# Scan blocks of the S5 branch moved one place earlier beside the attention heads, and one gate product moved behind them

## What was changed

Scan block 7 leaves attention step 0 and stands ahead of the values projection; blocks 8 to 13 stand in steps 0 to 5, steps 6 and 7 have none, block 14 has its inputs in step 8, and block 15 has them behind the first output product. Gate product 7 moves from step 8 to the place ahead of output product 6, its sigmoid is taken straight from its PSUM tile, and its weight panel moves behind the third `ym` panel in the stream. The output parts of the scan blocks move with them: block 5 ahead of the values projection, 6 to 13 in steps 0 to 7, 14 behind output product 4, 15 ahead of output product 7. On VectorE the blocks 14 and 15 stand ahead of the first and the second multiplication of the output products; on ScalarE the tables of block 14 stand behind the copy of step 8's values, those of block 15 behind seven sigmoids.

```diff
--- before.py
+++ after.py
@@ -159,8 +159,8 @@
 
 
 
-GM_FIRST = 6
-GM_AT = {**{h: h for h in range(GM_FIRST)}, 8: 7}
+GM_FIRST, GM_LAST = 6, 7
+S5_AT = {**{h: 8 + h for h in range(6)}, 8: 14}
 
 
 def psum_order():
@@ -195,6 +195,8 @@
             s5_out(2 + h // 3)
     for c in range(4):
         add("kn", c, "act")
+    s5_in(7)
+    s5_out(5)
     for t in range(NT):
         add("v", t, "act")
     for h in range(H1 + 2):
@@ -203,21 +205,25 @@
                 add("s", 4 * h + qt, "act")
         if h >= 2:
             add("o", h - 2, "act")
-        if h < H1:
-            s5_in(7 + h)
-        if h in GM_AT:
-            add("gm", GM_AT[h], "act")
+        if h < GM_FIRST:
+            add("gm", h, "act")
+        if h in S5_AT:
+            s5_in(S5_AT[h])
         if 1 <= h <= H1:
             for qt in range(NT):
                 add("pt", 4 * (h - 1) + qt, "act" if qt % 2 else "dve")
-        if h == H1:
+        if h < H1:
+            s5_out(6 + h)
+    for m in range(KD):
+        if m == 6:
+            add("gm", GM_LAST, "act")
+        if m == 7:
+            s5_out(15)
+        add("ym", m, "dve")
+        if m == 0:
             s5_in(15)
-        if h <= H1:
-            s5_out(5 + h)
-    for m in range(KD):
-        add("ym", m, "dve")
-        if m in (1, 4):
-            s5_out(14 + m // 4)
+        if m == 4:
+            s5_out(14)
     for c in range(4):
         add("memT", c, "act")
     for i in range(8):
@@ -325,7 +331,7 @@
 G_UNITS = 3 * KD // 2
 Z_UNITS = 3
 F0 = G_UNITS + Z_UNITS
-SIGS = KD
+SIGS = GM_FIRST + 1
 
 
 def panel_plan():
@@ -336,8 +342,9 @@
     p += [("krope", 0, ("krope", 0)), ("gm", GM_FIRST, ("gm", GM_FIRST))]
     p += [("q", i, ("q", 4 * i + 3)) for i in range(2)]
     p += [("kn", 0, ("kn", 3)), ("v", 0, ("v", 3))]
-    p += [("gm", m, ("gm", m)) for m in GM_AT.values()]
-    p += [("ym", i, ("ym", 2 * i + 1)) for i in range(4)]
+    p += [("gm", m, ("gm", m)) for m in range(GM_FIRST)]
+    p += [("ym", i, ("ym", 2 * i + 1)) for i in range(3)]
+    p += [("gm", GM_LAST, ("gm", GM_LAST)), ("ym", 3, ("ym", 7))]
     for q in range(KD // 2):
         p += [("gs", m, ("unit", 3 * q)) for m in (2 * q, 2 * q + 1)]
         p += [("glu", m, ("unit", 3 * q + 2)) for m in (2 * q, 2 * q + 1)]
@@ -1232,29 +1241,33 @@
                         mm = nc.tensor.matmul(tile("o", g)[r, k * P:T], v_tok[:, k, 64 * g:64 * g + 64],
                                               probsT(g)[:, k, k * P:T], start=(k == 0), stop=(k == NT - 1))
                     close(mm, "o", g)
-                if h < H1:
-                    s5_in(7 + h)
-                if h in GM_AT:
-                    gm(GM_AT[h])
+                if h < GM_FIRST:
+                    gm(h)
+                if h in S5_AT:
+                    s5_in(S5_AT[h])
                 if 1 <= h <= H1:
                     g = h - 1
                     for qt in range(NT):
                         pe.wait_ge(probs_ready, 4 * g + qt + 1)
                         turn("pt", 4 * g + qt, [probs(g, qt)[:, k * P:(k + 1) * P] for k in range(qt + 1)])
-                if h == H1:
-                    s5_in(15)
-                if h <= H1:
-                    s5_out(5 + h)
+                if h < H1:
+                    s5_out(6 + h)
 
 
             for m in range(KD):
+                if m == 6:
+                    gm(GM_LAST)
+                if m == 7:
+                    s5_out(15)
                 if m % 2 == 0:
                     need("ym", m // 2)
                 if m == 0:
                     evac("o", 7)
                 product("ym", m, mcols("ym", m // 2, 4, 4 * (m % 2)), [fm(oT, k) for k in range(4)])
-                if m in (1, 4):
-                    s5_out(14 + m // 4)
+                if m == 0:
+                    s5_in(15)
+                if m == 4:
+                    s5_out(14)
 
             def g_product(n, p, w, x, kn):
                 i = PART[p]
@@ -1901,12 +1914,13 @@
                 full("kn", c)
                 nc.scalar.activation(fm(khat, 2 * c)[0:64, :], tile("kn", c)[0:64, :], ACT.Copy)
                 nc.scalar.activation(fm(khat, 2 * c + 1)[0:64, :], tile("kn", c)[64:128, :], ACT.Copy).then_inc(act_evac, 1)
+            s5_tables(7)
             for t in range(NT):
                 copy("v", t, v_tok[:, t, :], tile("v", t)[:, :])
             act.dma_start(scratch["y"][0:CAP * PITCH, :], a["zeros"].broadcast_to([CAP * PITCH, D])).then_inc(y_pad, 16)
             for h in range(H1 + 2):
-                if h <= H1:
-                    s5_tables(7 + h)
+                if h in S5_AT and h < H1:
+                    s5_tables(S5_AT[h])
                 if h < H1:
                     for qt in range(NT):
                         exp("s", 4 * h + qt, 4 * h + qt, probs(h, qt), (qt + 1) * P,
@@ -1915,8 +1929,10 @@
                     g = h - 2
                     r = slice(64 * (g % 2), 64 * (g % 2) + 64)
                     copy("o", g, fm(oT, g // 2)[r, :], tile("o", g)[r, :])
-                if h in GM_AT:
-                    copy("gm", GM_AT[h], gm_home[GM_AT[h]], tile("gm", GM_AT[h])[:, :])
+                if h < GM_FIRST:
+                    copy("gm", h, gm_home[h], tile("gm", h)[:, :])
+                if h == H1:
+                    s5_tables(S5_AT[h])
                 if 1 <= h <= H1:
                     g = h - 1
                     for qt in (1, 3):
@@ -1931,9 +1947,12 @@
                 act.wait_ge(y_ready, j + 1)
                 nc.scalar.activation(fm(yT, j), fm(yT, j), ACT.Gelu_apprx_tanh).then_inc(gelu_ready, 1)
 
-            act.wait_ge(act_evac, plan.done("gm", KD - 1))
-            for m in range(KD):
+            act.wait_ge(act_evac, plan.done("gm", GM_FIRST - 1))
+            for m in range(GM_FIRST + 1):
                 nc.scalar.activation(fm(merged, m), gm_home[m], ACT.Sigmoid).then_inc(gate_ready, 1)
+            s5_tables(15)
+            full("gm", GM_LAST)
+            nc.scalar.activation(gm_home[GM_LAST], tile("gm", GM_LAST)[:, :], ACT.Sigmoid).then_inc(act_evac, 1)
             for j in range(NT):
                 gelu(j)
 
@@ -2444,6 +2463,7 @@
                     s5_core(4 + h // 3)
                 if h == 4:
                     s5_y(0)
+            s5_core(7)
 
             def softmax_max(name, i, m, width):
 
@@ -2474,26 +2494,28 @@
                 if h < H1:
                     for qt in range(NT):
                         softmax_max("s", 4 * h + qt, 4 * h + qt, (qt + 1) * P)
-                if h < H1:
-                    s5_core(7 + h)
+                if h in S5_AT and h < H1:
+                    s5_core(S5_AT[h])
                 if 1 <= h <= H1:
                     g = h - 1
                     for qt in (0, 2):
                         turned("pt", 4 * g + qt, g, qt, (qt + 1) * P, "o" if g >= 2 else None, g - 2)
-                if h == H1:
-                    s5_core(15)
-                if h in (2, 6):
+                if h in (1, 5):
                     s5_y(1 + h // 4)
                 if h < H1:
                     softmax_scale("s", 4 * h, lambda qt: probs(h, qt))
 
             for m in range(KD):
+                if m < 2:
+                    s5_core(14 + m)
+                if m == 7:
+                    s5_y(3)
                 full("ym", m)
-                dve.wait_ge(gate_ready, m + 1)
+                if m == GM_LAST:
+                    dve.wait_ge(act_evac, plan.done("gm", m))
+                else:
+                    dve.wait_ge(gate_ready, m + 1)
                 tt(fm(merged, m), tile("ym", m)[:, :], fm(merged, m), ALU.mult).then_inc(dve_evac, 1)
-                if m == 4:
-                    dve.wait_ge(gate_ready, GM_FIRST + 1)
-                    s5_y(3)
             dve.wait_ge(dve_evac, plan.done("ym", KD - 1))
             def add_parts(n, x, kept_at, bank_of):
                 p1, u2, u3, u4 = [kept_at(i) for i in range(4)]
```

## The computation

```python
def one_block(args):                       # causal attention, per head
    s = (einsum(qn, k_nope) + einsum(qr, k_rope)) * scale
    p = softmax(where(mask, s, -inf))
    return einsum('bhqk,bkhd->bqhd', p, v)
y_mla = attn.reshape(B, S, H * V_HEAD) @ w_mla_o

bu_r = einsum('bsgh,gph->bsgp', uf, bbar_r)    # S5
bu_i = einsum('bsgh,gph->bsgp', uf, bbar_i)
_, _, xr, xi = lax.associative_scan(_complex_affine_combine, (a_r, a_i, bu_r, bu_i), axis=1)
y = einsum('bsgp,ghp->bsgh', xr, c_re) - einsum('bsgp,ghp->bsgh', xi, c_im)
y = gelu(y + d * uf)
val, gate = split(y @ w_glu, 2)
y_s5 = val * sigmoid(gate)

merged = sigmoid(g_mla) * y_mla + sigmoid(g_s5) * y_s5
return merged @ w_out
```

## Baseline

| what | us |
|---|---|
| median of 3 runs | 2031.43 (2030.95 to 2036.3) |
| profiled execution | 2030.95, its span 2029.1 |
| TensorE matmul busy | 1902.3 (94%) |
| VectorE busy | 978.5 (48%) |
| ScalarE busy | 506.6 (25%) |
| GpSimd busy | 329.2 (16%) |
| mean granted clock of TensorE | 0.985 |

### Profiler output for the unedited kernel

How to read it: one execution, slowest core, us unless ns; L and a number is a source line. 1 busy time by engine, 2 the same in 40 slices (tenths; PEclk the granted TensorE clock), 3 DMA queues, 4 the chain that set the end, 5 groups by cost and what they waited for, 6 DMA issues and landing times. The chain is left out here.

```text
span 2029.1 us, 27894 instructions
## 1 busy us (share of the span) xinstructions
PE 1902.3 (94%) x10670; PEld 1052.4 (52%) x10670; DVE 978.5 (48%) x2031; ACT 506.6 (25%) x1118; POOL 329.2 (16%) x297
## 2 busy tenths in 40 slices
PE   8999989999997999999999898999998899999997
PEld 3334436855543344444333333347745588888443
DVE  4888666734267223232222323723466455454643
ACT  2345641110310233333333332221236100000000
POOL 0554440000025301010000013400023000000000
PEclk9999999999998999999999999999999999999998
DMA  6127644213235999999999999804310122222311
GB/s 243 62 72 230 235 93 165 83 42 127 104 123 205 312 402 396 404 402 398 394 385 384 390 387 387 327 29 154 137 42 1 42 83 83 84 98 88 125 62 41
DMA packets 75743, 396.89 MB, mean 196 GB/s; under 512 B 12306, under 2 KB 12562, under 8 KB 58640
## 3 DMA queue, kind: packets, MB, share of 16 engines
q1 hardware_dynamic: 45936, 303.58, 39.6%
q10 hardware_dynamic: 16880, 58.52, 8.5%
q0 software_dynamic: 12848, 33.74, 4.5%
HBM read 374.66 MB, written 55.09 MB: 212 GB/s over the span
## 5 line engine op out<-in xcount | busy, mean ns | idle before, releaser
L2790 DVE COPY slab<-bank 32x512 f32<-32x512 f32 x124 | 80.8, 688 | 402.9 <-PE bank L1469 402.9
L1088 PE MATMUL bank<-ring,slab 128*128 128x512 f32 (+1 forms) x608 | 254.1, 577 | 6.9 <-DVE slab L2272 3.8
L1461 PE MATMUL bank<-slab 128*32 128x512 f32 x1536 | 227.8, 597 | 22.8 <-DMA ring<-w_exp_down 17.4
L1461 PE MATMUL bank<-ring,slab 128*32 128x512 f32 x1536 | 230.7, 603 | 16.1 <-DMA slab<-w_exp_down 11.7
L1469 PE MATMUL bank<-ring,slab 128*32 128x512 f32 x512 | 227.4, 597 | 0.0
L1469 PE MATMUL bank<-slab 128*32 128x512 f32 x480 | 214.2, 600 | 0.0
L1088 PEld LDWEIGHTS bank<-ring,slab 128*128 128x128 f32 x608 | 115.6, 192 | 139.0 <-issue 130.6
L3186 POOL TENSOR_TENSOR small<-small 128x1 f32<-128x1 f32 (+2 forms) x30 | 27.5, 921 | 820.3 <-DVE small L2269 820.3
L1461 PEld LDWEIGHTS bank<-slab 128*32 128x32 f32 x1536 | 69.5, 110 | 154.8 <-issue 149.1
L1088 PE MATMUL bank<-slab,ring 128*128 128x512 f32 (+1 forms) x368 | 148.2, 559 | 1.6 <-ACT slab L1824 0.9
L1461 PEld LDWEIGHTS bank<-ring,slab 128*32 128x32 f32 x1536 | 72.7, 111 | 148.1 <-issue 148.0
(11 more groups left out here) (344 smaller groups left out, 3076.1 us busy)
## 6 DMA issues: line engine op xcount, KB each, us to landing
ring<-stream SPq DMA_DIRECT2D x177, 512.0 KB, 4.5
slab<-w_exp_gu SPq DMA_DIRECT2D x32, 2048.0 KB, 24.6
ring<-w_exp_gu SPq DMA_DIRECT2D x32, 2048.0 KB, 23.6
ring<-w_exp_down SPq DMA_DIRECT2D x32, 1024.0 KB, 27.6
slab<-w_exp_down SPq DMA_DIRECT2D x32, 1024.0 KB, 27.4
y_rows<-zeros ACTq DMA_DIRECT2D x1, 24960.0 KB, 128.8
y_rows<-slab ACTq DMA_DIRECT2D x64, 384.0 KB, 10.3
gb<-rows ACTq DMA_DIRECT2D x5, 512.0 KB, 4.9
```

The costliest lines, as they stand in the source:

```text
L1088: mm = nc.tensor.matmul(dst, lhs[k], rhs[k], start=(k == 0), stop=(k == len(lhs) - 1))
L1461: mm = nc.tensor.matmul(g_bank[32 * g:32 * g + 32, :], x[:, k, 32 * g:32 * g + 32], w[:, 512 * k:512 * k + 512], start=(k == 0), stop=(k = ...
L2790: i = nc.vector.tensor_copy(ye[b % 2][32:64, 512 * half:512 * half + 512], bank[5 + half][96:128, :])
```

## A guess before measuring

The prediction took TensorE to bound attention heads 0 to 5, so only waits could go: 11.3 us removed less 4.8 us new is 6.5 us saved, from 2031.4 to 2025.2 us, range 2020.0 to 2030.5.

## Timing with the edit

Slower: a run takes 0.63% more time than it did.

| | before | after |
|---|---|---|
| median of 10 runs, us | 2033.22 (2030.12 to 2036.3) | 2044.81 (2040.02 to 2052.11) |
| ratio to before, 95% interval | 1 | 1.0063 (1.0049 to 1.0078) |
| span of the profiled execution, us | 2029.1 | 2039.2 |
| PE busy, us | 1902.3 | 1902.7 |
| mean granted clock | 0.985 | 0.986 |

The change made the kernel slower by 0.63%. TensorE does the same work; what was added is waiting. The last two rows say where: the whole loss of this trace, 11.0 us, has arisen when the last output product is done, and behind it nothing is lost. Ahead of the attention steps the changed kernel is still 0.8 us in front: the key products (`kn`), up to which TensorE's list is the same in both, start at 129.34 us before and at 128.54 us after.

The account below looks back on a forecast made before the run.

Parts of the forecast that it names:

- The failed step: Attention stage: TensorE bounds heads 0 to 5 and its work stays the same, so only waits can go.
- The removed waits: Late attention stage: waits on VectorE and ScalarE, a slowed product and a loss before the output products, 11.3 us.
- two waits on VectorE: Heads 6 and 7, where VectorE still runs a whole scan block in each: TensorE waits 2.24 and 5.16 us.
- four small ones on ScalarE: TensorE's small waits on ScalarE near the end of the attention stage, an estimated 1.2 us together.
- a product slowed by the clock: The values product behind the second wait on VectorE takes 4.33 us instead of 2.37.
- 0.73 us ahead of the first output product: End of the attention stage: 0.73 us lost there, counted among what could go.
- The new waits: End of the attention stage: waits the change would add, 4.8 us, set against the 11.3 us.
- 3 us ahead of the values of head 7: New wait there, as ScalarE builds block 14's tables (4.65 us) while the last transposes follow that block's scan inputs.
- 0.8 us ahead of the output products: New wait estimated at the end of the attention stage, 0.8 us.
- 1 us in heads 6 and 7: New wait of about 1 us there, where maxima, exponentials and scaling become a chain.
- The slower case that was named: Attention's end: close gaps halve the clock longer, output products wait for banks of blocks 14 and 15; 2038 us; slower 0.05.

## Looking back

### Why the prediction was wrong

The forecast was a gain of 6.5 us, to 2025.2 us with a range of 2020.0 to 2030.5 and 0.05 for slower; measured was a loss, 2044.81 us against 2033.22.

**Main cause.** Attention runs as a pipeline over heads, one head per step. The change also swapped two pieces of TensorE's work inside attention steps 0 to 5: the gate product (7.13 us) went ahead of the inputs of the scan block. VectorE therefore starts its block late, after some 5.0 us of idle time in a full step (2.76 us before), the copy of a transpose that stands behind the block comes late, and the fourth score tile of the next step, which takes the bank of that transpose, waits 2.24 to 2.53 us. A step went from 17.45 to 20.1 us. With that swap alone undone in the changed kernel it took 2027.22 us beside 2031.59 of the kernel before; with that swap alone put into the kernel before it took 2049.74 us beside 2031.59. With the swap left in the changed kernel, but the scan inputs and VectorE's block placed behind the transposes and their copies, no score tile waited and a full step took 17.44 us, so it is through the late copy that the swap costs; that kernel took 2037.65 us, as it lost 5.5 us in step 6 by other waits.

**The failed step** is the sentence that TensorE's work stays the same, so that only waits can go, with TensorE taken as the bound of steps 0 to 5. The work did stay the same (busy 1902.3 and 1902.7 us). But in those steps TensorE was the bound by a margin that hung on the order: VectorE's 8 us block was hidden beside a 7 us product. The moved blocks were followed through the end of the stage, while the place of the scan inputs inside the full steps was overlooked, so the forecast had no new wait in steps 2 to 6. The trace of the kernel before would have told. There the block and the first copy take 8.2 us (213.96 to 222.18 us), the fourth score tile and the values 3.5 us (209.23 to 212.70 us), the gate product 7.1 us, and from the start of the scan inputs to VectorE's block it is 1.3 us (212.70 to 213.96 us). With the gate product between the copy and the next inputs these form one loop of 20.1 us, against 17.45 us of TensorE's work in a step, and 20.1 us is what a step then took.

**The removed waits.** The forecast counted 11.3 us that could go: two waits on VectorE of 2.24 and 5.16 us, four small ones on ScalarE, a product slowed by the clock and 0.73 us ahead of the first output product. That was right but for the last: with the order of the kernel before put back in the changed kernel, the two waits on VectorE and the four small ones are gone, and 0.73 us ahead of the first output product is still there, as the forecast had allowed for with a new 0.8 us.

**The new waits** were said to be 3 us ahead of the values of head 7, 0.8 us ahead of the output products, and 1 us in heads 6 and 7. With the order put back they measured 3.12, 0.73 and, in step 6, 0.45 us, besides 0.55 us ahead of the gate product of step 2. Left out of the forecast was the clock behind the 3.12 us: the values product took 3.88 us instead of 2.37. Together that is 6.4 us of new losses instead of 4.8, which leaves 4.9 us of gain; from the last point ahead of attention where both run the same work (129.34 us before, 128.35 us here) to the first product behind the output products (323.51 and 317.42 us) it was 194.17 - 189.07 = 5.1 us, where 6.5 was predicted. In total time that kernel's ratio was 0.9985 (0.9968 to 1.0002), so in the whole kernel a gain isn't proven. In the changed kernel itself the wait in step 6 was 2.14 us: the 1 us for heads 6 and 7 was too small there.

**The sum.** From that kernel to the changed one the same stretch grew by 205.99 - 189.07 = 16.9 us. The five waits ahead of the fourth score tile make 2.53 + 2.23 + 2.24 + 2.24 + 2.24 = 11.5 us. Each such step is longer by 20.10 - 17.45 - 2.24 = 0.4 us more than its wait, 2 us in five. By the timelines 0.27 us of the 0.4 lie between the last matmul of the third score tile and the values (3.90 us from start to start with the wait of 2.24, against 1.39 before), where the matmuls no longer overlap those ahead of them, and the rest where the gate product and the transposes are followed by other work than before. One stretch at low clock at 221 us made three groups take 2.08, 0.64 and 2.83 us instead of 1.13, 0.38 and 2.37, 1.7 us. The wait ahead of the transposes of head 5 grew from 0.45 to 2.14 us, 1.7 us. That is 16.9 us. Less the gain of 5.1 us it leaves the 11.8 us by which the change lengthened that stretch in the traces (194.17 to 205.99 us); the medians moved by 11.6.

**The slower case that was named**, the clock and the banks held by blocks 14 and 15 beside the output products, did not come: behind the first output product TensorE ran without a gap in the changed kernel, even though VectorE read the second output tile only at 308.12 us.

The gap that repeats at the same place is the mark to look for: the Trainium skill, "Perfetto Trace Analysis", section "Optimization Strategy", says that the same gap repeating on the engine that should be saturated can mean that there isn't enough PSUM for the next tile. The trace agrees in part: the gap of 2.24 us does end with a bank coming free, but with the same 7 banks it goes away when the order is put back, so here the bank was held too long rather than one bank too few.

### What to carry to other kernels

When a diff moves work between pipeline steps, read the order inside each step as well, and for every engine that hides beside another write down the loop: from its inputs to its last result, from that result through the buffer that it frees to the next inputs. If that sum is longer than the bound engine's work per step, the step is as long as the loop, whatever the busy shares say. Work that feeds another engine belongs ahead of the long product that feeds none, and short copies that free a bank belong ahead of a long block.

### What the runs showed of the hardware

VectorE's scaling of probabilities in SBUF (four instructions of 128x128 to 128x512 fp32) took 1.27 to 1.28 us while GpSimd was idle and 4.05 to 5.45 us while GpSimd ran elementwise operations on SBUF, in the kernel before as well (4.56, 4.06 and 4.76 us in steps 2, 6 and 7). The Trainium skill, "Trainium Architecture — The Big Picture", section "What this means for kernel authors", says that VectorE and GpSimd share a port pair, held as an exclusive lock rather than split. The trace agrees that they contend: the same four instructions took 3.2 to 4.3 times as long. In the full steps of the changed kernel this fell into idle time of VectorE. In the run with the copies of the transposes ahead of VectorE's block it became part of 5.5 us of waits in one step.

The granted clock fell behind waits shorter than the 5.16 us of the kernel before, too. Behind a wait of 2.87 to 3.47 us a values product took 3.67 to 4.06 us instead of 2.37 in all four other kernels, and in the changed kernel the clock averaged 0.57 in 289 to 293 us. It averaged 0.91 there in 220 to 240 us, where TensorE had waited 2.53, 2.23 and 2.24 us in three steps in a row, yet it did not fall at the same waits of the next two steps. In the kernel before with the gate product put ahead of the scan inputs it averaged 0.72 in 168 to 174 us, although TensorE had been busy for 17.98 of the 18 us before and then waited only 0.15 and 0.18 us.
